# Query norms taken in the query projections instead of the attention loops

## The chip, the cores and the metric

The kernel runs on one core of a Trainium2 chip. The metric is the device time of one execution in microseconds (us); the median of several runs counts. The core's engines are TensorE (PE in the rows, its weight loads PEld), VectorE (DVE), ScalarE (ACT), GpSimd (POOL) and SyncE (SP), which issues most DMAs.

## The reference, cut to what matters

One layer of a streaming encoder for 1024 prompt tokens and 8 x 16 sample tokens, 1152 in all. Each query and key head of 64 numbers is divided by its root mean square before the scores:

```python
def rms_norm(x, w):
    y = x * lax.rsqrt(jnp.mean(x * x, axis=-1, keepdims=True) + EPS)
    return y * w

xn = rms_norm(x, norm_w)
h, gb, gc, q, k, v, g_conv, g_attn = jnp.split(xn @ w_in, SPLITS, axis=-1)
q = rms_norm(q.reshape(b, t, N_KV_HEADS, GROUP, HEAD_DIM), q_norm_w)
k = rms_norm(k.reshape(b, t, N_KV_HEADS, HEAD_DIM), k_norm_w)
...
s = jnp.einsum('bcqhgd,bckhd->bchgqk', q, k) * SCALE
s = jnp.where(valid, s, NEG_INF)
p = softmax(concat([s, sink]))[..., :-1]
o = jnp.einsum('bchgqk,bckhd->bcqhgd', p, v)
```

Behind the attention come a gated merge with the convolution branch, an output projection and a feed-forward block.

## The kernel before, in words

The kernel is written engine by engine, with semaphores placed by hand; each engine runs its instructions in the order in which they are written. There is no scheduler.

**Feature units.** Projections with transposed results (keys, queries, convolution branch, gates) are done in feature units (`feature_unit`, L1424): 128 features by 384 of the 1152 tokens, 24 matmuls (8 slices of the inner dimension, each as three products of rounded and low parts). A feature has three units, g = 0, 1, 2, each in PSUM bank g. `gemm_ready` counts finished units, and the eviction of a bank raises `bank_free[g]`, for which the unit three later waits. Weights come in slabs of 128 features: SP loads one, ScalarE rounds it (`split_hi`, L686), GpSimd subtracts the rounded part (`split_lo`, L505), TensorE waits for `w_lo`.

**Keys.** Two features, six units w = 0 to 5. ScalarE squares the bank into `S` (the tile `gate` in the rows, L761), TensorE multiplies the squares by a block matrix of ones in full float32, which is two instructions in the trace (`k_mean_square`, L1464, called as a hook ahead of slice 3 of the next unit, the last one outside a unit). ScalarE takes the root from bank 3 or 4 (`k_root`, L747, into `kr`, the tile `branch`), VectorE the reciprocal (L1052), and scales the bank into `kT` (L1054).

**Queries.** Eight features, in a hardware loop of two passes of four (L1505). ScalarE copies each bank into `O` (L782); nothing else is done to them. VectorE has no work here.

**Border.** TensorE transposes some small constants and the last keys (L1513 to L1518), VectorE copies them out (L1058 to L1062, `kout` last), ScalarE waits for `kout`, issues two stores and goes on with a slab and the exponentials.

**Attention.** A hardware loop of two passes (L1617), each of eight steps t and two more features. In a step, three units of the next projections run between three score blocks u: two of four prompt heads each, and one of the sample. For every step GpSimd stages rounded and low queries and keys (`stage`, L574) and also squares the queries (`sqst`, `sqs`). `s0` (L1525) sums these squares with four products of 128 x 2 and one of 128 x 1, and transposes a cache block; VectorE adds the epsilon (L1068), GpSimd raises to the power -1/2 (`rs`, L615). The factor enters the maximum of the scores (L1093) and as the scale of the exponentials (L819). `s0` of the next step stands in the middle of a step's third unit, that of step 0 ahead of a pass. `s1` makes scores, `s2` transposes probabilities, `s3` multiplies by the values. `s1` of a block waits for the exponentials of the block before (`exp_done`).

## Time and profile before

| | |
|---|---|
| median of 3 runs | 1735.15 us (1734.3 to 1735.35) |
| profiled execution | 1736.61 us, its span 1734.1 us |
| mean granted clock of TensorE | 0.994 |
| TensorE busy | 1694.2 us, 98% of the span |
| VectorE, ScalarE, GpSimd busy | 889.5, 655.0 and 886.8 us |
| chain that ended last | TensorE 82%, issue 9%, VectorE 4%, GpSimd 3%, ScalarE 1% |

Times in the trace count from the first instruction of the span. What the profile calls busy includes the pipelined end of a matmul, so the distance from start to start tells more of a matmul's cost than its duration. The key projections run from 48.7 to 78 us, the queries to 178 us, the two attention passes to 558 us.

### The profile page before, as it was taken

The numbers are of one execution on the slowest core, as the hardware profiler recorded it, in microseconds if no ns is written. First come the engines' busy times: TensorE is split into PE (matmuls) and PEld (weight loads), VectorE is DVE, ScalarE is ACT, GpSimd is POOL, SyncE is SP. The second block draws the span as 40 slices with busy tenths as digits, with TensorE's granted clock in tenths as the row PEclk, the third lists the DMA queues.
The fourth block names the chain that finished last, engine by engine and source line by source line (L and its number), as shares of the span: only waits on it lengthen the run. The fifth ranks groups of instructions, "written<-read, shape, count | busy, mean of one in ns | idle before, by whom it ended". The sixth has DMA issues, their size and how long they took to land.

```text
span 1734.1 us, 29442 instructions
## 1 busy us (share of the span) xinstructions
PE 1694.2 (98%) x10942; PEld 1598.9 (92%) x10942; DVE 889.5 (51%) x1548; ACT 655.0 (38%) x1382; POOL 886.8 (51%) x793
## 2 busy tenths in 40 slices
PE   7999999999999999999998999999979999999999
PEld 7999999989999999999886999999879999999998
DVE  5400465535554323312568766757766555565555
ACT  6221555535554211111116454454444333333331
POOL 3412555344552221212235887887887665666662
PEclk9999999999999999999999999999989999999999
DMA  5221111111111111113120333233323223222222
GB/s 172 52 45 48 40 35 35 30 32 43 34 37 36 37 44 43 41 44 145 51 85 25 98 98 113 83 105 116 98 80 116 81 91 97 74 74 74 91 80 85
DMA packets 143157, 121.68 MB, mean 70 GB/s; under 512 B 33202, under 2 KB 124750, under 8 KB 143024
## 3 DMA queue, kind: packets, MB, share of 16 engines
q1 hardware_dynamic: 130400, 115.89, 21.5%
q10 hardware_dynamic: 11984, 3.61, 0.9%
q8 instruction: 81, 1.33, 0.3%
q0 software_dynamic: 640, 0.43, 0.1%
q14 instruction: 52, 0.43, 0.1%
HBM read 114.58 MB, written 5.32 MB: 69 GB/s over the span
## 4 chain that ended last, share of the span: by engine, by line
PE 82%; issue 9%; DVE 4%; POOL 3%; ACT 1%; DMA 0%; SPq 0%; POOLq 0%; DVEq 0%; ACTq 0%
PE banks L1436 27%; PE banks L1721 27%; PE banks L1784 15%; PE banks L1663 4%; PE banks L1605 2%; PE banks L1587 2%; PE banks L1459 1%; POOL w_lo L506 1%; PE banks L1567 1%; PE banks L1612 1%; DVE xc_full L1265 1%; PE banks L1534 1%; DVE w_sums L1257 1%; DVE X L1289 0%; DVE xn_f L1029 0%
## 5 line engine op out<-in xcount | busy, mean ns | idle before, releaser
L1436 PE MATMUL banks<-x_hi,w_hi 128*128 128x384 f32 x1200 | 412.8, 344 | 0.0
L1436 PE MATMUL banks<-x_hi,w_lo 128*128 128x384 f32 x1200 | 402.5, 335 | 0.0
L1436 PE MATMUL banks<-x_lo,w_hi 128*128 128x384 f32 x1200 | 402.1, 335 | 0.0
L506 POOL TENSOR_TENSOR w_lo<-w_raw,w_hi 128x1024 fp32r<-128x1024 f32 x44 | 113.3, 2574 | 428.6 <-ACT w_hi L690 428.5
L1721 PE MATMUL banks<-xc_hi,ring_a 128*128 128x256 f32 (+1 forms) x1200 | 251.5, 299 | 9.6 <-ACT prod L960 5.6
L1436 PEld LDWEIGHTS banks<-x_hi,w_hi 128*128 128x128 f32 x1200 | 226.3, 189 | 5.1
L1436 PEld LDWEIGHTS banks<-x_lo,w_hi 128*128 128x128 f32 x1200 | 226.0, 188 | 0.8
L1436 PEld LDWEIGHTS banks<-x_hi,w_lo 128*128 128x128 f32 x1200 | 225.7, 188 | 0.0
L1721 PEld LDWEIGHTS banks<-xc_hi,ring_a 128*128 128x128 f32 x1200 | 199.2, 192 | 10.8 <-issue 5.0
L652 POOL TENSOR_TENSOR ring_a<-raw_f,ring_a 128x512 fp32r<-128x512 f32 x133 | 188.4, 1428 | 27.8 <-ACT ring_a L918 26.3
L1721 PE MATMUL banks<-xc_lo,ring_a 128*128 128x256 f32 (+1 forms) x600 | 179.1, 299 | 0.0
L1369 DVE TENSOR_TENSOR X<-banks,X 128x512 f32<-128x512 f32 x198 | 128.6, 684 | 40.8 <-PE banks L1784 40.8
L1784 PE MATMUL banks<-ring_a,h_act 128*128 128x512 f32 x618 | 143.7, 390 | 0.0
L1784 PEld LDWEIGHTS banks<-ring_a,h_act 128*128 128x128 f32 x618 | 115.0, 188 | 24.4 <-DVE X L1369 1.2
L1721 PE MATMUL banks<-xc_hi,ring_o 128*128 128x256 f32 (+1 forms) x640 | 134.7, 296 | 0.0
L652 POOL TENSOR_TENSOR ring_a<-w_sums,ring_a 128x512 fp32r<-128x512 f32 x63 | 87.8, 1394 | 83.7 <-ACT ring_a L918 83.7
L690 ACT ACTIVATE w_hi<-w_raw 128x1024 fp32r<-128x1024 f32 x60 | 63.4, 1057 | 153.3 <-PE banks L1436 89.8
L1721 PEld LDWEIGHTS banks<-xc_lo,ring_a 128*128 128x128 f32 x600 | 115.4, 192 | 0.4
L918 ACT ACTIVATE ring_a<-raw_f 128x512 fp32r<-128x512 f32 x133 | 81.8, 626 | 86.4 <-PE banks L1784 58.5
L1721 PEld LDWEIGHTS banks<-xc_hi,ring_o 128*128 128x128 f32 x640 | 105.7, 190 | 0.2
L819 ACT ACTIVATE probs<-banks,soft,rs 128x256 f32<-128x256 f32 x144 | 79.8, 562 | 63.7 <-DVE soft L1095 63.6
L652 POOL TENSOR_TENSOR ring_o<-raw_f,ring_o 128x512 fp32r<-128x512 f32 x66 | 95.7, 1459 | 8.4 <-ACT ring_o L918 7.9
(219 smaller groups left out, 3263.6 us busy)
## 6 DMA issues: line engine op xcount, KB each, us to landing
w_raw<-in_w_in SPq DMA_DIRECT2D x104, 256.0 KB, 3.2
raw_f<-in_w_gate SPq DMA_DIRECT2D x88, 256.0 KB, 3.7
raw_f<-in_w_up SPq DMA_DIRECT2D x88, 256.0 KB, 3.7
raw_f<-in_w_down SPq DMA_DIRECT2D x88, 256.0 KB, 3.6
X<-in_x_prompt SPq DMA_DIRECT2D x16, 512.0 KB, 8.6
w_raw<-in_w_out SPq DMA_DIRECT2D x16, 256.0 KB, 3.0
out_y_prompt<-X SPq DMA_DIRECT2D x16, 256.0 KB, 2.0
cache_v_twice<-in_cache_v ACTq DMA_DIRECT2D x34, 64.0 KB, 2.3
```

The costliest lines, as they stand in the source:

```text
L506: gp.tensor_tensor(ws[slab.slot][1][:, :], raw[slab.slot][:, :], ws[slab.slot][0][:, :].bitcast(F32), ALU.subtract).then_inc(w_lo, 1)
L652: gp.tensor_tensor(slot_view(n, 1), slot_source(n), slot_view(n, 0).bitcast(F32), ALU.subtract).then_inc(f_lo, 1)
L690: act.activation(ws[slab.slot][0][:, :], raw[slab.slot][:, :], ACT.Copy).then_inc(w_hi, 1)
L819: act.activation(p[:, h, :], scores[:, h, :], ACT.Exp, bias=soft[:, 2, h:h + 1], scale=scale, accum_out=soft[:, 4, h:h + 1])
L918: act.activation(slot_view(n, 0), slot_source(n), ACT.Copy).then_inc(f_hi, 1)
L1369: dve.tensor_tensor(x, banks[:, row_bank(n), :], x, ALU.add).then_inc(y_free, 1)
L1436: mm = pe.matmul(banks[:, bank, 0:G], ws[slot][w][:, kt * P:(kt + 1) * P], xs[x][:, kt, g * G:(g + 1) * G], start=(kt == 0 and n == 0), st ...
L1587: mm = pe.transpose(banks[:, 5 + k, h * P:(h + 1) * P], Pb[:, (3 * t + u) % 2, h, k * P:(k + 1) * P], ident[:, :])
L1605: mm = pe.matmul(banks[HD * e:HD * (e + 1), 7, s * P:(s + 1) * P], vst[:, par, k, HD * s:HD * (s + 1)], PT[:, k, 2 * s + e, :], start=(k = ...
L1663: mm = pe.matmul(banks[:, bank, :], acts[act_slot][:, k, x, t * P:(t + 1) * P], ws[slot][w][:, k * 512:(k + 1) * 512], start=(k == 0 and n ...
L1721: mm = pe.matmul(banks[:, bank, 0:nb], ring(n)[:, w, k * P:(k + 1) * P], xc[x][:, X_OF_PROD[j], k, 0:nb], start=(start and k == 0 and z == 0),
L1784: mm = pe.matmul(banks[:, row_bank(n), :], rows, ring(SLOT0[r] + 2 * hf + k)[:, w, :], start=(k == 0 and o == 0), stop=(k == 1 and o == 2))
```

## The change

The norms of the queries are taken as those of the keys are, at the eviction of each query unit. ScalarE squares the bank twice: in float32 into `S`, and rounded into `sq_split`. VectorE subtracts the rounded square from the full one (`head_low`). TensorE sums both with the rounded block matrix, two products in place of one in full float32 (`head_sums`, now ahead of slice 7 of the next unit, for keys and queries, the last one behind the border's transposes). ScalarE takes the root (`head_root`), VectorE the reciprocal and the product with the bank, which evicts it into `O` (`head_scale`). In the attention loops the squares, their sums, the power and the factors fall away.

```diff
+            gp.wait_ge(consts_made, 10)
+            gp.tensor_copy(blockones[:, :], ones_f[:, :]).then_inc(consts_made, 1)
...
             def stage(i, t):
-                    gp.wait_ge(s0_done, q)
...
-                for b in range(0, 4, 2):
-                    q_b = O[:, bass.ds(4 * i + b, 2), t * P:(t + 1) * P]
-                    gp.tensor_tensor(sqst[:, b:b + 2, :], q_b, q_b, ALU.mult)
...
-                q_bd = qs[:, par, :, :, :].rearrange("p s h c -> p (s h c)")
-                gp.tensor_tensor(sqs[:, :, :, :].rearrange("p s h c -> p (s h c)"), q_bd, q_bd, ALU.mult)\
-                    .then_inc(sq_staged, 1)
...
-                gp.wait_ge(s0_used, q + 1)
-                gp.tensor_tensor(rs[:, par, :], ms[:, par, :], neghalf[:, :], ALU.pow).then_inc(rs_ready, 1)
...
+            def head_squares(bank, w):
+
+                act.wait_ge(gemm_ready, w + 1)
+                if not isinstance(w, int) or w >= 2:
+                    act.wait_ge(h_ms, w - 1)
+                act.activation(S[:, bank[1], :], banks[:, bank[0], 0:G], ACT.Square)
+                act.activation(sq_split[:, bank[1], 0, :], banks[:, bank[0], 0:G], ACT.Square).then_inc(h_sq, 1)
+
+            def head_root(bank, w, f, scale, bias):
+
+                act.wait_ge(h_ms, w + 1)
+                if not isinstance(f, int) or f > 0:
+                    act.wait_ge(bank_free[bank[0]], f)
+                act.activation(kr[:, bank[0], :], banks[:, 3 + bank[1], 0:G], ACT.Sqrt, bias=bias, scale=scale).then_inc(h_sd, 1)
...
             for w in range(6):
+                head_squares((w % 3, w % 2), w)
+                head_root((w % 3, w % 2), w, w // 3, 1.0 / HD, eps[:, :])
                 if w == 2:
                     split_hi(Slab(4), "f", 0)
...
                 for j in range(4):
                     split_hi(Slab(Q_SLAB + j + 1, 4, i), "f", Q_FEAT + 4 * i + j - 1)
                     for g in range(NG):
-                        act.wait_ge(gemm_ready, 3 * (Q_FEAT + 4 * i + j) + g + 1)
-                        act.activation(O[:, bass.ds(4 * i + j, 1), g * G:(g + 1) * G].rearrange("p a c -> p (a c)"),
-                                       banks[:, g, 0:G], ACT.Copy).then_inc(bank_free[g], 1)
+                        bank, w = (g, (3 * j + g) % 2), 3 * (Q_FEAT + 4 * i + j) + g
+                        head_squares(bank, w)
+                        head_root(bank, w, Q_FEAT + 4 * i + j, 1.0, eps64[:, :])
...
-                    scale = rs[:, par, c:c + 1]
-                    act.activation(p[:, h, :], scores[:, h, :], ACT.Exp, bias=soft[:, 2, h:h + 1], scale=scale,
+                    act.activation(p[:, h, :], scores[:, h, :], ACT.Exp, bias=soft[:, 2, h:h + 1],
                                    accum_out=soft[:, 4, h:h + 1])
...
+            def head_low(bank, w):
+
+                dve.wait_ge(h_sq, w + 1)
+                dve.tensor_tensor(sq_split[:, bank[1], 1, :], S[:, bank[1], :], sq_split[:, bank[1], 0, :].bitcast(F32),
+                                  ALU.subtract).then_inc(h_lo_sq, 1)
+
+            def head_scale(bank, w, out, weight=None):
+
+                dve.wait_ge(h_sd, w + 1)
+                dve.reciprocal(kr[:, bank[0], :], kr[:, bank[0], :]).then_inc(h_rs, 1)
+                dve.wait_ge(h_rs, w + 1)
+                if weight is None:
+                    ins = dve.tensor_tensor(out, banks[:, bank[0], 0:G], kr[:, bank[0], :], ALU.mult)
+                else:
+                    ins = dve.scalar_tensor_tensor(out=out, in0=banks[:, bank[0], 0:G], scalar=weight, in1=kr[:, bank[0], :],
+                                                   op0=ALU.mult, op1=ALU.mult)
+                ins.then_inc(bank_free[bank[0]], 1)
+
             for w in range(6):
                 a, g = divmod(w, 3)
+                head_low((g, w % 2), w)
+                head_scale((g, w % 2), w, kT[:, a, P + g * G:P + (g + 1) * G], knw[:, :])
+            with dve.Fori(0, 2) as i:
+                for j in range(4):
+                    for g in range(NG):
+                        bank, w = (g, (3 * j + g) % 2), 3 * (Q_FEAT + 4 * i + j) + g
+                        head_low(bank, w)
+                        head_scale(bank, w, O[:, bass.ds(4 * i + j, 1), g * G:(g + 1) * G].rearrange("p a c -> p (a c)"))
...
-                dve.tensor_scalar(ms[:, par, :], banks[:, 7, 0:9], HD * EPS, None, ALU.add)
...
-                dve.wait_ge(rs_ready, STEPS * i + t + 1)
-                dve.wait_ge(soft_done, 6 * z + 1)
-                dve.tensor_tensor(st[1], st[0], r, ALU.mult).then_inc(soft_done, 1)
...
+            def head_sums(parity, w):
+
+                pe.wait_ge(h_lo_sq, w + 1)
+                if isinstance(w, int) and w < 2:
+                    pe.wait_ge(v_done, NT)
+                else:
+                    pe.wait_ge(h_sd, w - 1)
+                for z in range(2):
+                    mm = pe.matmul(banks[:, 3 + parity, 0:G], blockones[:, :], sq_split[:, parity, z, :], start=(z == 0),
+                                   stop=(z == 1), skip_group_check=True)
+                mm.then_inc(h_ms, 1)
...
-                    feature_unit(a, a or None, g, {3: lambda: k_mean_square(w - 1)} if w else {})
-            k_mean_square(5)
+                    feature_unit(a, a or None, g, {7: lambda: head_sums((w - 1) % 2, w - 1)} if w else {})
...
                     for g in range(NG):
-                        feature_unit(j % 2, Q_FEAT + 4 * i + j, g)
+                        w = 3 * (Q_FEAT + 4 * i + j) + g - 1
+                        feature_unit(j % 2, Q_FEAT + 4 * i + j, g, {7: lambda: head_sums((3 * j + g + 1) % 2, w)})
...
             mm.then_inc(kt_ready, 1)
+            head_sums(1, 3 * PAIR_FEAT - 1)
...
             def s0(i, t):
-                pe.wait_ge(sq_staged, q + 1)
...
-                for h in range(4):
-                    pe.matmul(banks[:, 7, 2 * h:2 * h + 2], sqst[:, h, :], ones2[:, :], start=True, stop=True)
-                pe.matmul(banks[:, 7, 8:9], sqs[:, :, :, :].rearrange("p s h c -> p (s h c)"), ones1[:, :],
-                          start=True, stop=True)
                 pe.transpose(banks[:, 7, P:2 * P], ck[:, par, :], ident[:, :]).then_inc(s0_done, 1)
...
             pe.wait_ge(masks_done, 21)
+            pe.wait_ge(h_sd, 3 * PAIR_FEAT)
```

Three places of the order of instructions. First VectorE, before, from the last key unit on; `k_sd` and `k_rs` are the semaphores of root and reciprocal:

```order
L1052 RECIPROCAL branch<-branch 128x384 [waits k_sd]
L1054 SCALAR_TENSOR_TENSOR kT<-banks,knw,branch 128x384 [waits k_rs]
L1058 COPY stT<-banks 128x128 [waits smallT]
L1059 TENSOR_SCALAR cwT<-banks 128x24
L1062 COPY branch<-banks 128x512 [waits kt_ready]
L1190 MEMSET u 128x2 [waits small_done]
```

The same place with the change; `head_sq` counts finished squares, `head_sd` roots, `head_rs` reciprocals. The rows from L1036 to L1045 recur for each of the twelve units of a pass:

```order
L1047 SCALAR_TENSOR_TENSOR kT<-banks,knw,branch 128x384 [waits head_rs]
L1055 UNCONDITIONAL_BRANCH
L1055 ISA
L1036 TENSOR_TENSOR sq_split<-gate,sq_split 128x384 [waits head_sq]
L1042 RECIPROCAL branch<-branch 128x384 [waits head_sd]
L1045 ISA [waits head_rs]
L1045 TENSOR_TENSOR O<-banks,branch 128x384
L1035 REGISTER_ALU
```

Between the keys' last scaling and the border's copies (now L1063 to L1067) there are 24 units of three VectorE operations each, and the wait for the reciprocal is an instruction of its own there.

Second TensorE, in a query unit with the change, from the last matmul of slice 6 on; `head_sq_lo` counts low squares. Before, only the L1436 rows stand here:

```order
L1436 MATMUL banks<-x_hi,w_lo 128x384
L1466 REGISTER_ALU
L1470 REGISTER_ALU [waits head_sq_lo]
L1472 MATMUL banks<-sq_split,blockones 128x384 [waits head_sd]
L1472 MATMUL banks<-sq_split,blockones 128x384
L1436 MATMUL banks<-x_hi,w_hi 128x384
L1436 MATMUL banks<-x_lo,w_hi 128x384
```

Three matmuls of the unit stand behind the pair that waits.

Third TensorE, in the third unit of the first attention step, before; `p_ready` counts blocks of probabilities:

```order
L1587 MATMUL banks<-ident,probs 128x128 [waits p_ready]
L1587 MATMUL banks<-ident,probs 128x128 x7
L1528 REGISTER_ALU
L1534 MATMUL banks<-ones,q_sq 128x2 [waits o_done,cache_in1,sq_staged]
L1534 MATMUL banks<-ones,q_sq 128x2 x3
L1535 MATMUL banks<-ones,q_sample_sq 128x1
L1537 MATMUL banks<-ident,cache_k_rows 128x128
L1436 MATMUL banks<-x_hi,w_hi 128x384
```

And with the change:

```order
L1582 MATMUL banks<-ident,probs 128x128 [waits p_ready]
L1582 MATMUL banks<-ident,probs 128x128 x7
L1532 MATMUL banks<-ident,cache_k_rows 128x128 [waits o_done,cache_in1]
L1436 MATMUL banks<-x_hi,w_hi 128x384
L1436 MATMUL banks<-x_lo,w_hi 128x384
```

The five sums are gone, the cache's transposition stays.

## Rows read from the trace of the kernel before

**Rows 1.** Stretches: length; busy us (instructions) of PE, PEld, DVE, ACT, POOL; granted clock; DMA

```profile
82.00:178.00 96.00, 96.00 (x556) 96.00 (x555) 0.41 (x1) 18.15 (x31) 25.08 (x19) 1.00 0.18 44
380.00:393.00 13.00, 10.56 (x72) 9.87 (x72) 5.02 (x12) 9.02 (x25) 9.96 (x17) 0.87 0.22 58
393.00:558.00 165.00, 164.31 (x1326) 154.42 (x1324) 93.48 (x222) 89.10 (x270) 74.24 (x112) 1.00 0.11 31
```

**Rows 2.** The chain that ended last, a key unit: start us, us, what

```profile
55.22 4.16 PE banks L1436 x24
```

**Rows 3.** Timeline of TensorE, key sums: start us, duration us, engine, line, operation

```profile
59.22 0.81 PE L1471 MATMUL banks<-gate,blockones 128*128 128x384 f32 x2
64.03 0.81 PE L1471 MATMUL banks<-gate,blockones 128*128 128x384 f32 x2
```

**Rows 4.** Timeline of ScalarE, the last key unit and the first query slab

```profile
77.09 0.49 ACT L761 ACTIVATE gate<-banks 128x384 f32<-128x384 f32 x1 [2.02 <-PE banks L1436]
78.58 0.58 ACT L753 ACTIVATE branch<-banks,eps 128x384 f32<-128x384 f32 x1 [1.00 <-PE banks L1471]
81.02 1.06 ACT L690 ACTIVATE w_hi<-w_raw 128x1024 fp32r<-128x1024 f32 x1 [1.85 <-issue]
```

**Rows 5.** Timeline of VectorE, the last key unit

```profile
79.20 2.55 DVE L1052 RECIPROCAL branch<-branch 128x384 f32<-128x384 f32 x1 [0.89 <-ACT branch L753]
81.79 0.62 DVE L1054 SCALAR_TENSOR_TENSOR kT<-banks,knw,branch 128x384 f32<-128x384 f32 x1
```

**Rows 6.** VectorE's groups of 384 elements: count, busy us, mean ns, idle before

```profile
L1052 DVE RECIPROCAL branch<-branch 128x384 f32<-128x384 f32 x6 | 15.3, 2553 | 21.8 <-ACT branch L753 21.8
...
L1181 DVE TENSOR_TENSOR O<-O,branch 128x384 f32 x24 | 14.1, 588 | 0.8
...
L1167 DVE TENSOR_TENSOR branch<-banks,branch 128x384 f32<-128x384 f32 x24 | 13.3, 555 | 31.5 <-PE banks L1436 31.5
...
L1054 DVE SCALAR_TENSOR_TENSOR kT<-banks,knw,branch 128x384 f32<-128x384 f32 x6 | 3.7, 618 | 0.2
```

**Rows 7.** Timeline of VectorE, a convolution; L1136 has its own waiting instruction ahead

```profile
599.37 0.62 DVE L1136 SCALAR_TENSOR_TENSOR branch<-u,cwT,branch 128x384 f32<-128x384 f32 x1 [0.15 <-DVE branch L1134]
```

**Rows 8.** Timeline of GpSimd, a query slab's low part

```profile
82.17 2.39 POOL L506 TENSOR_TENSOR w_lo<-w_raw,w_hi 128x1024 fp32r<-128x1024 f32 x1 [12.19 <-ACT w_hi L690]
```

**Rows 9.** Line 1136 alone: durations in ns, least, median, largest

```profile
L1136 DVE SCALAR_TENSOR_TENSOR branch<-u,cwT,branch x64: 339/619/2570, 214.4 to 785.7; 128x384 f32<-128x384 f32 x32, 128x256 f32<-128x256 f32 x16, 128x128 f32<-128x128 f32 x16
```

**Rows 10.** Timeline at the border to attention, three engines

```profile
179.30 0.69 DVE L1062 COPY branch<-banks 128x512 f32<-128x512 f32 x1 [0.20 <-PE banks L1518]
...
183.59 0.57 ACT L819 ACTIVATE probs<-banks,soft,rs 128x256 f32<-128x256 f32 x1
...
186.04 0.40 PE L1557 MATMUL banks<-mask,halves 64*128 64x256 bf16 x4 [0.20 <-ACT soft L822]
```

**Rows 11.** Timeline of TensorE in one attention step, second and third unit

```profile
232.33 1.03 PE L1587 MATMUL banks<-ident,probs 128*128 128x128 f32 x8
233.12 0.42 PE L1436 MATMUL banks<-x_hi,w_hi 128*128 128x384 f32 x1
...
239.49 1.04 PE L1587 MATMUL banks<-ident,probs 128*128 128x128 f32 x8
240.37 0.95 PE L1534 MATMUL banks<-ones,q_sq 128*128 128x2 f32 x8
...
241.46 0.42 PE L1436 MATMUL banks<-x_hi,w_hi 128*128 128x384 f32 x1
```

**Rows 12.** Timeline at the turn to the second attention pass

```profile
382.38 0.17 DVE L1068 TENSOR_SCALAR ms<-banks 128x9 f32<-128x9 f32 x1 [2.47 <-issue]
...
384.82 0.24 DVE L1093 TENSOR_TENSOR soft<-soft,rs 128x4 f32<-128x4 f32 x1 [0.88 <-POOL rs L615]
385.19 0.21 DVE L1095 SCALAR_TENSOR_TENSOR soft<-sinkb,soft 128x4 f32<-128x4 f32 x1
...
387.88 0.40 PE L1557 MATMUL banks<-mask,halves 64*128 64x256 bf16 x4 [2.44 <-ACT soft L822]
```

More of the change, by code:

```diff
@@ L230, in build @@
         ones2 = sb("ones2", [P, 2])
-        ones1 = sb("ones1", [P, 1])
+        eps64 = sb("eps64", [P, 1])
         tails = sb("tails", [P, KT, 2 + 2 * DEC_B])
@@ L275, in build @@
         v_ready, v_half_used, v_done = sem("v_ready"), sem("v_half_used"), sem("v_done")
-        k_ms, k_sd, k_rs = sem("k_ms"), sem("k_sd"), sem("k_rs")
+        h_sq, h_lo_sq = sem("head_sq"), sem("head_sq_lo")
+        h_ms, h_sd, h_rs = sem("head_ms"), sem("head_sd"), sem("head_rs")
         kt_ready, kout_done = sem("kt_ready"), sem("kout_done")
         pads_done, masks_done = sem("pads_done"), sem("masks_done")
-        qs_staged, sq_staged, k_step = sem("qs_staged"), sem("sq_staged"), sem("k_step")
+        k_step = sem("k_step")
         qk_staged, v_staged = sem("qk_staged"), sem("v_staged")
-        s0_done, s0_used, rs_ready = sem("s0_done"), sem("s0_used"), sem("rs_ready")
+        s0_done, s0_used = sem("s0_done"), sem("s0_used")
         s1_done, s2_done, s3_done = sem("scores_done"), sem("probsT_done"), sem("pv_done")
@@ L593, in stage @@
                     own = ones2[:, s:s + 1].broadcast_to([P, 4 * DEC_T]).rearrange("p (h c) -> p h c", h=4)
-                    gp.tensor_tensor(qs[:, par, s, :, :], q_s, own, ALU.mult).then_inc(qs_staged, 1)
-                gp.wait_ge(qs_staged, 2 * q + 2)
-                q_bd = qs[:, par, :, :, :].rearrange("p s h c -> p (s h c)")
-                gp.tensor_tensor(sqs[:, :, :, :].rearrange("p s h c -> p (s h c)"), q_bd, q_bd, ALU.mult)\
-                    .then_inc(sq_staged, 1)
+                    gp.tensor_tensor(qs[:, par, s, :, :], q_s, own, ALU.mult)
                 for dst in (k_hi[:, par, :], k_full[:, :]):
@@ L1048, in _ @@
             dve.wait_ge(const_in, 16 * 15)
+            def head_low(bank, w):
[12 more added lines that the diff above has]
+                ins.then_inc(bank_free[bank[0]], 1)
             for w in range(6):
                 a, g = divmod(w, 3)
-                dve.wait_ge(k_sd, w + 1)
-                dve.reciprocal(kr[:, w % 3, :], kr[:, w % 3, :]).then_inc(k_rs, 1)
-                dve.wait_ge(k_rs, w + 1)
-                dve.scalar_tensor_tensor(out=kT[:, a, P + g * G:P + (g + 1) * G], in0=banks[:, g, 0:G], scalar=knw[:, :],
-                                         in1=kr[:, w % 3, :], op0=ALU.mult, op1=ALU.mult).then_inc(bank_free[g], 1)
+                head_low((g, w % 2), w)
[6 more added lines that the diff above has]
+                        head_scale(bank, w, O[:, bass.ds(4 * i + j, 1), g * G:(g + 1) * G].rearrange("p a c -> p (a c)"))
             dve.wait_ge(smallT, 2)
@@ L1086, in softmax_bias @@
                 else:
-                    r, sink = rs[:, par, 8:9], sinkS[:, bass.ds(i, 1)]
+                    sink = sinkS[:, bass.ds(i, 1)]
                     st = [soft[:, k, 0:1] for k in range(4)]
@@ L1105, in denominator @@
                 dve.tensor_tensor(soft[:, 6, 0:n], soft[:, 4, 0:n], soft[:, 5, 0:n], ALU.add).then_inc(soft_done, 1)
-                dve.wait_ge(soft_done, 6 * z + 5)
+                dve.wait_ge(soft_done, 5 * z + 4)
                 dve.reciprocal(soft[:, 6, 0:n], soft[:, 6, 0:n]).then_inc(soft_done, 1)
@@ L1462, in v_unit @@
                 return mm
-            def k_mean_square(w):
-                pe.wait_ge(sq_done, 1 + NT + w + 1)
-                if w < 2:
+            def head_sums(parity, w):
+                pe.wait_ge(h_lo_sq, w + 1)
+                if isinstance(w, int) and w < 2:
                     pe.wait_ge(v_done, NT)
                 else:
-                    pe.wait_ge(k_sd, w - 1)
-                pe.matmul(banks[:, 3 + w % 2, 0:G], blockones[:, :], S[:, w % 2, :], start=True, stop=True)\
-                    .then_inc(k_ms, 1)
+                    pe.wait_ge(h_sd, w - 1)
[3 more added lines that the diff above has]
+                mm.then_inc(h_ms, 1)
             norm_transpose(0)
```

50 lines of the change are left out of this document (16 added, 34 removed).

## Prediction

> **What bounds the kernel now.** I began with busy time by stretch. In the query projections (82 to 178 us) TensorE is busy 96.00 of 96.00 us, and in an attention loop (393 to 558 us) 164.31 of 165.00 us; the other engines are under 60% busy in either [rows 1]. So time there is TensorE's own work, and what the change takes from it or adds to it counts fully, as long as no wait takes its place. The one stretch in which TensorE is not full is the turn from the first attention loop pass to the second (380 to 393 us): 10.56 of 13.00 us, with the granted clock at 0.87 instead of 1.00 [rows 1].
>
> Next I took the unit of work. One feature unit, 24 matmuls of 384 columns, takes 4.16 us [rows 2], 0.173 us a matmul. A key unit with its sum of squares recurs every 64.03 - 59.22 = 4.81 us [rows 3], so one unrounded sum costs 4.81 - 4.16 = 0.65 us. A rounded product of the same shape is priced like the matmuls around it, 0.173 us; a pair 0.35 us. A query unit with its pair thus needs 4.16 + 0.35 = **4.51 us** of TensorE.
>
> Then the chain that a norm runs through, by the timelines of the three engines, since this chain now runs 24 times more.
>
> **The new chain, step by step.** On VectorE the order is: low square of unit w, reciprocal of w, scaling of w, low square of w+1. TensorE's pair for w+1 needs the low square of w+1; the root needs the pair. So one pair waits for the whole chain of the one before, and the chain's length is the least time from unit to unit:
>
> - Release of the pair to start of the root. The one sum that stands outside a unit shows it: its square ends at 77.09 + 0.49 = 77.58, the root starts at 78.58 [rows 3, 4], 1.00 us with an unrounded sum of 0.65. With a pair of 0.35: 0.70 us.
> - Root 0.58 us; 79.16 to 79.20 hand-over 0.04 [rows 4, 5].
> - Reciprocal of 384 elements: 2.55 us, six times alike [rows 6]. This is the term that decides.
> - Scaling: keys 0.62 + 0.04 us [rows 5, 6]; queries, a product with PSUM, 0.56 us [rows 6]. Ahead of the query's scaling stands a separate waiting instruction (the ISA row of the order). Where one stands ahead of a dependent operation today, VectorE idles 0.15 us [rows 7]: 0.71 us.
> - Low square, two SBUF operands: 0.56 us, between the 0.555 and 0.588 of like groups [rows 6].
>
> Keys: 0.70 + 0.58 + 0.04 + 2.55 + 0.66 + 0.56 = 5.09 us. Queries: 0.70 + 0.58 + 0.04 + 2.55 + 0.71 + 0.56 = **5.14 us**, longer than 4.51. TensorE will wait some 0.6 us in each query unit, in the middle of the unit, ahead of its last three matmuls. The place of the pair does not matter then; the chain's length does. Three banks are enough: the scaling of w ends some 4.6 us after its pair is released, and bank w is wanted by unit w+3, 6 us after it.
>
> Two extra delays. ScalarE splits the next slab right behind the root of a feature's last unit (1.05 us, from 1.28 after the release), GpSimd subtracts from 2.4 to 4.8 (2.39 us [rows 8]), and the low square is due at 4.6. A two-operand VectorE instruction that met such a split took 2570 ns at worst against a median of 619 [rows 9], so it waits for the split's end: 0.2 us, 8 times, 1.6 us. Behind the last key root ScalarE first issues the cache loads: today the slab split starts 81.02 - 78.58 = 2.44 us after that root starts [rows 4]. Then the squares of the first query unit end 5.1 us after the release, the split on GpSimd runs from 4.3 to 6.7, and the low square ends at 7.25 instead of 5.09: 2.16 us, once. The Trainium skill (SBUF — State Buffer, section "SBUF: two separate sides") says that whichever of a VectorE instruction with two SBUF inputs and a GpSimd one comes first keeps the shared ports to its end. By that rule these 3.8 us are paid in full, and VectorE's squares could in turn delay the splits; without it the total would be 3.8 us less. The 2570 ns agree with the rule.
>
> Now the sum. The first pair: before, the sum of w=1 stands at 59.22, that of w=0 4.81 earlier; it moves 12 matmuls later, 59.22 - 4.81 + 12 x 0.173 = 56.5. Its chain is 5.0 us: w=1 is released at 61.5. To w=5: 4 x 5.09 = 20.4, 81.9. To w=6: 5.09 + 2.16, 89.1. To w=29: 23 x 5.14 = 118.2 and 8 x 0.2: **208.9**.
>
> **The border to attention.** VectorE does the scaling of w=29 (ends 4.6 us after its release) ahead of the small copies that the change leaves behind it (1.1 us, kout last): 5.7. ScalarE waits for kout, issues two stores, loads its table, splits a slab and starts the exponentials: 183.59 - 179.99 = 3.60 us after kout today [rows 10]. The second score block follows 186.04 - 183.59 = 2.45 us later. So that block starts at 208.9 + 5.7 + 3.6 + 2.45 = 220.7, where it stood at 186.04: **+34.7 us**. TensorE waits twice there, some 3 us for the last low square and some 5 us for the exponentials.
>
> **Attention.** Removed: per step four sums of 128 x 2, one of 128 x 1. In a unit with them, the transposes start at 239.49 and the unit goes on at 241.46, 1.97 us; in one without, 232.33 to 233.12, 0.79 us [rows 11]. The transposition of the cache stays, an eighth of 0.79. Saved: 1.97 - 0.79 - 0.10 = 1.07 us, 14 times (seven steps in each pass): **-15.0 us**. The two first steps lie in the border sums. The squares and the power on GpSimd and one product on VectorE go too, but TensorE does not wait for them except at the second pass: VectorE waits there 0.88 us for the power, multiplies (384.82 to 385.19) and before that reads the sums (0.08) [rows 12]; the rest of the chain up to 387.88 is the same: **-1.3 us**.
>
> **Clock.** After the 2.44 us wait at 387.88 [rows 12] the granted clock of the 13 us is 0.87 [rows 1], 0.13 x 13 = 1.7 us lost, the lower of the two levels (1.2 GHz) for a quarter of it. The waits at the first border are longer, so I add one such fall: **+1.7 us**. It could be none or two.
>
> ScalarE has two squares and a root, 1.5 us, where it had one copy of 0.49, with a unit of 5.1 us to do it in. The weight slabs are split 4.8 us after the pair and wanted two units later; the loads on SP follow the splits with the same slack. These I cost at nothing. One more GpSimd copy at the start hides behind the first load.
>
> Sum: +34.7 - 15.0 - 1.3 + 1.7 = **+20.1 us**. The profiled execution took 1736.6 us, 1.5 above the median of 1735.15, so 1735.2 + 20.1 = **1755 us**.
>
> **Bounds.** Each 0.1 us of the chain is 2.8 us. Without the 0.11 of the separate wait and with operations that start under the end of the one before: -0.2, so -5.6. With the register instructions that also stand ahead of the pair, as dear as the one on VectorE, and the low square at 0.588: +0.2, +5.6. The holds: 0 to 3.8. VectorE and ScalarE idle some 2.5 us at the attention loop's turn [rows 12]; the projections' loop, new on VectorE, may show this at its entry and its turn: 0 to +5. Clock: 0 to 3.4. Not all fall on one side: **1744 to 1768**.
>
> **Rivals.**
> 1. *Code stalls lengthen the chain.* The loop's entry and turn cost 2.5 us each on VectorE, where nothing hides them: 1755 + 5 = 1760. For it the idle 2.47 us at 382.38 [rows 12]; against it that this loop's body is far shorter. Chance 0.12.
> 2. *The chain fits under the unit; faster.* The mechanism is TensorE's own work: it decides if the chain is below 4.51 us, which asks for a reciprocal under 1.9 us or a low square that does not wait behind the scaling. Then: keys 6 x (0.35 - 0.65) = -1.8 and -0.6 for the sum outside a unit; queries 24 x 0.35 = +8.3; border some +5.6; attention -16.3; with no fall of the clock -4.8: 1730. Against it six equal reciprocals [rows 6]. Chance 0.06.
> 3. *The change doesn't shorten attention.* If the sums hid waits for the exponentials, the 15.0 us stay: 1770. Against it 0.69 us of idle time in 165 [rows 1]. Chance 0.06.
> The forecast as summed: 0.76.
>
> Faster or slower means by over 0.2%, 3.5 us, about what a measurement can tell. Rival 2 is mostly faster: 0.06, with 0.05 for no change (a shorter chain than any bound above); slower 0.89.
>
> **What would show it.** Waits of TensorE for the low square, some 0.6 us, in nearly every query unit; pairs 5.1 us apart; the last pair near 209 us, the second score block near 221; a step of attention 1.07 us shorter. Pairs 4.5 us apart, with no such waits, would prove the forecast wrong.

## The result, and the profile after

The changed kernel takes **1748.86 us** (median of four runs, 1748.03 to 1750.69); the kernel before took 1735.25 us (four runs) beside it. The ratio is 1.0082, with a 95% interval from 1.0069 to 1.0094: 0.8% slower, 13.6 us. Forecast were 1755 us and +20.1; the sign, the mechanism and the range held, and the time forecast was 6 us too long. The profiled execution took 1750.69 us with a span of 1748.9, 14.8 more than the span before; the working below goes by these spans.

The page of the changed kernel, part 1 (busy time of each engine), first: TensorE has as much work as before, VectorE 66 us more, GpSimd 54 us less. None of these tells where the 14.8 us are.

```profile
PE 1694.3 (97%) x10830; PEld 1591.7 (91%) x10830; DVE 955.8 (55%) x1562; ACT 664.2 (38%) x1436; POOL 832.8 (48%) x729
```

The waits of TensorE tell it: total, times, longest, of the changed kernel.

```profile
PE banks L1472 <- DVE sq_split L1036: 13.8, 28, 3.0
...
PE banks L1552 <- ACT soft L806: 4.6, 2, 2.3
...
PE banks L1532 <- ACT branch L745: 1.0, 1, 1.0
...
PE banks L1532 <- issue: 0.4, 1, 0.4
```

Line 1472 is the pair of sums, line 1036 the low square: TensorE waited for it in 28 of 30 units. In the stretch of [rows 1] TensorE is now busy 88.13 of 96.00 us instead of 96.00 (windows, columns as there):

```profile
82.00:178.00 96.00, 88.13 (x471) 82.76 (x472) 66.45 (x54) 30.69 (x60) 14.35 (x6) 0.98 0.15 35
```

One turn of the chain, from the pair of one unit to the pair of the next, by the timelines of TensorE, ScalarE and VectorE:

```profile
110.79 0.62 PE L1472 MATMUL banks<-sq_split,blockones 128*128 128x384 f32 x2 [0.27 <-DVE sq_split L1036]
111.45 0.58 ACT L745 ACTIVATE branch<-banks,eps 128x384 f32<-128x384 f32 x1 [3.66 <-PE banks L1472]
112.06 2.55 DVE L1042 RECIPROCAL branch<-branch 128x384 f32<-128x384 f32 x1 [1.33 <-ACT branch L745]
114.76 0.56 DVE L1045 TENSOR_TENSOR O<-banks,branch 128x384 f32 x1
115.23 0.55 DVE L1036 TENSOR_TENSOR sq_split<-gate,sq_split 128x384 fp32r<-128x384 f32 x1
115.92 0.61 PE L1472 MATMUL banks<-sq_split,blockones 128*128 128x384 f32 x2 [0.32 <-DVE sq_split L1036]
```

From 110.79 to 115.92 are 5.13 us: 0.66 to the start of the root, 0.61 to that of the reciprocal, 2.70 to the scaling, 0.47 to the low square, 0.69 to the next pair. The units before and after it are 5.06 and 5.20 us long, and so on to the last pair at 208.04 us; the forecast had 5.14 and 208.9.

Behind the last key unit, TensorE and GpSimd, where the cache loads make the split late:

```profile
82.06 0.61 PE L1472 MATMUL banks<-sq_split,blockones 128*128 128x384 f32 x2 [0.27 <-DVE sq_split L1036]
89.33 0.61 PE L1472 MATMUL banks<-sq_split,blockones 128*128 128x384 f32 x2 [2.48 <-DVE sq_split L1036]
95.52 0.51 PE L1472 MATMUL banks<-sq_split,blockones 128*128 128x384 f32 x2
```
```profile
86.45 2.34 POOL L503 TENSOR_TENSOR w_lo<-w_raw,w_hi 128x1024 fp32r<-128x1024 f32 x1 [13.84 <-ACT w_hi L675]
```

The first distance is 7.27 us (forecast 5.09 + 2.16 = 7.25). The second is 6.19 with no wait in it: the granted clock fell, to 0.66 in the mean of the five microseconds from 90 (windows of the changed kernel):

```profile
90.00:95.00 5.00, 5.00 (x22) 5.00 (x21) 3.57 (x3) 1.44 (x3) 0.00 (x0) 0.66 0.49 105
```

The border, to be read beside [rows 10], and the second turn, beside [rows 12] (timelines of three engines):

```profile
208.04 0.62 PE L1472 MATMUL banks<-sq_split,blockones 128*128 128x384 f32 x2 [3.04 <-DVE sq_split L1036]
...
212.77 0.68 DVE L1067 COPY branch<-banks 128x512 f32<-128x512 f32 x1
...
217.06 0.46 ACT L803 ACTIVATE probs<-banks,soft 128x256 f32<-128x256 f32 x1
...
219.12 0.40 PE L1552 MATMUL banks<-mask,halves 64*128 64x256 bf16 x4 [2.29 <-ACT soft L806]
...
412.70 0.40 PE L1552 MATMUL banks<-mask,halves 64*128 64x256 bf16 x4 [2.34 <-ACT soft L806]
```

The second score block starts at 219.12, 33.1 us later than at 186.04 [rows 10]. At the second turn it starts at 412.70, only 24.8 later than at 387.88 [rows 12].

An attention step, as [rows 11]: its third unit stops for 272.46 - 271.56 = 0.90 us, where it stopped 1.97.

```profile
271.56 0.71 PE L1582 MATMUL banks<-ident,probs 128*128 128x128 f32 x5
...
272.43 0.27 PE L1532 MATMUL banks<-ident,cache_k_rows 128*128 128x128 f32 x1
272.46 0.42 PE L1436 MATMUL banks<-x_hi,w_hi 128*128 128x384 f32 x1
```

For the attention loops as a whole, the last group of products with values of the first pass, the first of the second pass, and its last, in the kernel before and in the changed one:

```profile
350.66 1.09 PE L1605 MATMUL banks<-probsT,v_stage 128*64 128x128 f32 x16
...
395.76 1.09 PE L1605 MATMUL banks<-probsT,v_stage 128*64 128x128 f32 x16
...
554.09 1.09 PE L1605 MATMUL banks<-probsT,v_stage 128*64 128x128 f32 x16
```
```profile
376.91 1.09 PE L1600 MATMUL banks<-probsT,v_stage 128*64 128x128 f32 x16
...
418.99 1.09 PE L1600 MATMUL banks<-probsT,v_stage 128*64 128x128 f32 x16
...
568.95 1.09 PE L1600 MATMUL banks<-probsT,v_stage 128*64 128x128 f32 x16
```

The changed kernel is 26.3 us behind at the first, 23.2 at the second, 14.9 at the third, and 14.8 at the end. So the loss lies ahead of the second score block but for 1.5 us of low clock just behind it, and from that block on the changed kernel gives back 18.3 us.

### The profile page after: what moved, and what is told of

Read it like the earlier page. It is cut to its first block, busy times and chain, and to the rows that moved or that the text cites. A ratio compares the mean times of both kernels' runs of the same rounds, so it can differ in the third digit from the quotient of the medians.

```text
span 1748.9 us, 29256 instructions
## 1 busy us (share of the span) xinstructions
PE 1694.3 (97%) x10830; PEld 1591.7 (91%) x10830; DVE 955.8 (55%) x1562; ACT 664.2 (38%) x1436; POOL 832.8 (48%) x729
## 4 chain that ended last, share of the span: by engine, by line
PE 85%; DVE 9%; issue 2%; ACT 2%; DMA 0%; ACTq 0%; SPq 0%; POOL 0%; DVEq 0%
PE banks L1436 29%; PE banks L1717 27%; PE banks L1780 15%; PE banks L1659 4%; DVE branch L1042 4%; PE banks L1600 2%; PE banks L1582 2%; PE banks L1459 1%; PE banks L1562 1%; PE banks L1472 1%; DVE sq_split L1036 1%; ACT branch L745 1%; PE banks L1607 1%; DVE xc_full L1265 1%; PE banks L1571 0%
## 5 line engine op out<-in xcount | busy, mean ns | idle before, releaser
L1436 PE MATMUL banks<-x_hi,w_hi 128*128 128x384 f32 x1200 | 412.1, 343 | 0.0
L1436 PE MATMUL banks<-x_hi,w_lo 128*128 128x384 f32 x1200 | 403.3, 336 | 0.0
L1436 PE MATMUL banks<-x_lo,w_hi 128*128 128x384 f32 x1200 | 402.8, 336 | 0.0
L1436 PEld LDWEIGHTS banks<-x_hi,w_hi 128*128 128x128 f32 x1200 | 226.6, 189 | 4.5 <-issue 0.4
L1436 PEld LDWEIGHTS banks<-x_lo,w_hi 128*128 128x128 f32 x1200 | 226.7, 189 | 0.0
L1436 PEld LDWEIGHTS banks<-x_hi,w_lo 128*128 128x128 f32 x1200 | 226.2, 189 | 0.0
L511 POOL TENSOR_TENSOR w_lo<-w_raw,w_hi 128x256 fp32r<-128x256 f32 x64 | 45.0, 733 | 170.3 <-ACT w_hi L675 170.3
L1042 DVE RECIPROCAL branch<-branch 128x384 f32<-128x384 f32 x30 | 76.6, 2553 | 43.6 <-ACT branch L745 43.6
```

Of the source, the lines that this page charges most:

```text
L511: ins = gp.tensor_tensor(ws[slab.slot][1][:, part], raw[slab.slot][:, part], ws[slab.slot][0][:, part].bitcast(F32), ALU.subtract)
L1042: dve.reciprocal(kr[:, bank[0], :], kr[:, bank[0], :]).then_inc(h_rs, 1)
L1436: mm = pe.matmul(banks[:, bank, 0:G], ws[slot][w][:, kt * P:(kt + 1) * P], xs[x][:, kt, g * G:(g + 1) * G], start=(kt == 0 and n == 0), st ...
```

## The experiments

Theory A is the forecast's: a norm's chain runs through VectorE, the low square of the next unit stands behind the scaling, and the chain's length (5.1 us) sets the distance of the units, not TensorE's work (4.51). Theory B: TensorE's own columns set it, because a pair costs more than 0.35 us. Theory C: the units are not it, but the border and the clock.

### The low square ahead of the scaling

```diff
                 dve.reciprocal(kr[:, bank[0], :], kr[:, bank[0], :]).then_inc(h_rs, 1)
+                if w + 1 < 3 * PAIR_FEAT:
+                    head_low(((w + 1) % 3, (w + 1) % 2), w + 1)
                 dve.wait_ge(h_rs, w + 1)
...
-            with dve.Fori(0, 2) as i:
...
+            head_low((0, 0), 0)
+            for w in range(3 * PAIR_FEAT):
+                head_out(w)
```

> Edit: VectorE takes the low square of unit w+1 between the reciprocal and the scaling of unit w (its loop is written out for that). Theory A (one serial chain over VectorE, with the scaling and the separate wait in it, sets the pace): the chain loses the scaling and its wait, 5.12 - 0.56 - 0.1 = about 4.5 us, as long as TensorE's own 4.51; pairs 4.5 to 4.6 us apart inside a feature, about 4.9 across a feature's border (the low square then falls under GpSimd's split); 16 x 0.57 + 8 x 0.2 + 5 x 0.5 = 13 to 14 us less than the changed kernel: 1735 us (1732 to 1739). Theory B (TensorE's own columns set the 5.1 us, a pair costs more than 0.35): the order on VectorE does not matter, pairs stay 5.1 apart, 1749. Theory C (the loss is the border and the clock, not the units): 1747 to 1749.

Measured: 1738.83 us (eight runs, 1736.08 to 1740.57), ratio to before 1.0021 (1.0010 to 1.0032): 10.0 us below the changed kernel by medians, and 14.3 by the two profiled executions (1736.35 and 1750.69), of which 12.6 stand at the last pair (195.44 for 208.04). Pairs, and the low square that meets GpSimd's split, on TensorE, VectorE and GpSimd:

```profile
91.49 0.51 PE L1474 MATMUL banks<-sq_split,blockones 128*128 128x384 f32 x2
96.00 0.51 PE L1474 MATMUL banks<-sq_split,blockones 128*128 128x384 f32 x2
101.10 0.62 PE L1474 MATMUL banks<-sq_split,blockones 128*128 128x384 f32 x2 [0.42 <-DVE sq_split L1036]
```
```profile
98.15 2.40 POOL L503 TENSOR_TENSOR w_lo<-w_raw,w_hi 128x1024 fp32r<-128x1024 f32 x1 [11.82 <-ACT w_hi L675]
...
99.63 1.34 DVE L1036 TENSOR_TENSOR sq_split<-gate,sq_split 128x384 fp32r<-128x384 f32 x1
```

Inside a feature the pairs are 4.51 us apart, or 4.61 to 4.67 right behind a wait, and TensorE does not wait; across a feature's border they are 5.10 apart. Theory A holds (at the border it had 4.9), B falls: the unit with its pair is TensorE's 4.16 + 0.35. C falls too, since the gain lies in the units.

### The norms' chain without its reciprocal

```diff
-                dve.reciprocal(kr[:, bank[0], :], kr[:, bank[0], :]).then_inc(h_rs, 1)
-                dve.wait_ge(h_rs, w + 1)
```

> The changed kernel in its own order, with the reciprocal left out of all 30 norms (keys and queries are multiplied by the root). Theory A: the chain is 5.12 - 2.59 = 2.5 us, TensorE sets 4.51 a unit; holds as with the low square first (5.1 and 4.64 across a feature's border, 7.1 behind the last key unit); the last pair 1.5 us and the exponentials 2 us earlier than there: 1735 us (1732 to 1738), 14 us below the changed kernel. Theory B (TensorE's own columns): 1747 to 1749.

Measured: 1731.72 us (ten runs, 1730.35 to 1734.29), 17.1 below the changed kernel. Pairs are 4.51 or 4.62 to 4.64 us apart inside a feature and 5.10 across a border, as with the low square first. With the order of the changed kernel kept and 2.59 us taken out (from root to scaling are 0.72 us, where they were 3.31), the chain fits under the unit: its length was the cost, and the reciprocal its largest link. The time is just below the range given: the wait behind the last key unit fell to 1.63 us, and the last pair came 2.59 us after the one before it.

### Without the holds

```diff
                 for j in range(4):
+                    gp.wait_ge(h_lo_sq, 3 * (Q_FEAT + 4 * i + j) + 1)
                     split_lo(Slab(Q_SLAB + j + 1, 4, i))
...
-                    split_hi(Slab(Q_SLAB + j + 1, 4, i), "f", Q_FEAT + 4 * i + j - 1)
                     for g in range(NG):
                         bank, w = (g, (3 * j + g) % 2), 3 * (Q_FEAT + 4 * i + j) + g
                         head_squares(bank, w)
+                        if g == 0:
+                            split_hi(Slab(Q_SLAB + j + 1, 4, i), "f", Q_FEAT + 4 * i + j - 1)
```

The first query slab is split behind the fourth key unit's squares in the same way, and `cache_loads(0, 0)` stands behind the fifth key unit's. First on top of the low square ahead of the scaling:

> Edit, on top of the low square ahead of the scaling: ScalarE splits the next slab behind the squares of a feature's first unit (not ahead of them), GpSimd waits for that unit's low square before its part of the split, and the cache loads are issued two key units earlier. Theory (across a feature's border the low square stands under GpSimd's split, 1.34 us in place of 0.49, and ScalarE's loads make this 2.5 us once): pairs 4.51 apart across the borders too, where 5.10 and 4.64 stand now: 8 x 0.72 = 5.8, one key border 0.6, and 7.1 - 4.5 = 2.6 behind the last key unit: 9 us less, 1730 us (1727.5 to 1732). Rival (the wait at the border is ScalarE's split ahead of the squares or the next slab, not the ports): only the 2.6 us or none come back, 1736 to 1739.

Measured: 1729.19 us (nine runs, 1726.15 to 1732.60), ratio to before 0.9968 (0.9958 to 0.9978). Between 56.58 and 182.77 us there are 28 distances of 4.50 or 4.51 us and no other; TensorE waits for a low square once, behind the border's transposes. Waits, and the windows of the projections:

```profile
PE banks L1476 <- DVE sq_split L1038: 2.3, 1, 2.3
```
```profile
83.00:178.00 95.00, 95.00 (x550) 95.00 (x549) 72.37 (x65) 36.31 (x70) 16.75 (x7) 1.00 0.17 39
```

The edit moves ScalarE's half of the split, GpSimd's half and the cache loads together, so the time alone doesn't tell which of them counted. The rows with the low square first do: ScalarE's squares ended at 98.84, the low square started at 99.63, right behind the reciprocal, and took 1.34 us instead of 0.49 while the split on GpSimd ran from 98.15 to 100.55. So that split held it; and behind the last key unit it held a low square for 2.05 us, since the cache loads had put the split late. The rule cited in the prediction (the Trainium skill, SBUF — State Buffer, section "SBUF: two separate sides") agrees: the low square ended at 100.97, about its own length behind the split's end.

The same edit on the changed kernel in its own order of VectorE:

> The changed kernel in its own order on VectorE, with the slab split, GpSimd's wait and the cache loads placed as in the run without holds. Theory: the chain stays, pairs 5.1 apart, since the holds cost 8 x 0.09 and 2.2 us once (and the fall of the clock behind that long wait, 1 to 1.7 us): 1745.5 us (1743.5 to 1747.5). Rival (the clock falls elsewhere instead, and the low square needs 0.64 us at the borders anyway): 1748.

Measured: 1747.88 us (five runs, 1745.48 to 1749.85), 1.0 below the changed kernel, with runs that overlap: as a time, inconclusive, just above the range given and at the rival's 1748. Place by place the theory holds for the pairs and the holds. The query pairs stay 5.03 to 5.13 apart, the last stands at 203.67 (208.04 in the changed kernel) and the second score block at 214.77, 4.4 us earlier. Behind it, this execution loses 3.5 us again, as the rival's first half has it (the clock falls elsewhere instead), and the windows show where: a lower granted clock at the second turn and in the feed-forward part that the edit doesn't touch. Of this run, and of the same stretches in the changed kernel:

```profile
400.00:420.00 20.00, 16.83 (x120) 15.66 (x121) 9.08 (x17) 11.98 (x35) 7.43 (x13) 0.91 0.15 40
1265.00:1315.00 50.00, 39.46 (x231) 35.50 (x230) 34.52 (x49) 24.25 (x45) 41.79 (x29) 0.83 0.28 90
```
```profile
404.00:424.00 20.00, 17.28 (x135) 15.83 (x134) 7.84 (x18) 11.85 (x35) 7.45 (x13) 1.00 0.15 40
1265.00:1315.00 50.00, 39.47 (x244) 35.69 (x243) 36.21 (x49) 24.45 (x45) 41.46 (x29) 0.90 0.26 87
```

### Attention alone

```diff
-                        head_squares(bank, w)
-                        head_root(bank, w, Q_FEAT + 4 * i + j, 1.0, eps64[:, :])
+                        act.activation(O[:, bass.ds(4 * i + j, 1), g * G:(g + 1) * G].rearrange("p a c -> p (a c)"),
+                                       banks[:, g, 0:G], ACT.Copy).then_inc(bank_free[g], 1)
```

> The attention part alone: the query projections leave out the norm of the queries (no squares, no sums, no root, no scaling; ScalarE copies the bank out as in the kernel before), and the attention loops stay as changed, without sums. Theory A (the change gives its gain in attention and loses it in the projections): 1735.2 - 15.0 - 1.7 (four short stops of TensorE that the sums brought) - 1.2 to 2.9 (second turn, with or without the fall of the clock) = 1716 us (1713 to 1719), second score block near 186. Rival: the loops are no shorter without the sums than the wait of the exponentials allows, 1725 or more.

Measured: 1722.50 us (four runs, 1722.04 to 1724.36), 13.1 below before and 6.5 above what was expected. Of the miss 4.6 us lie ahead of attention: the second score block stands at 190.66, not near 186. The keys, with two rounded sums, run through the same chain (pairs 4.89 to 5.14 us apart where the unrounded sums stood 4.81 apart [rows 3]), and the last key's pair, outside a unit, waits 3.85 us for its low square:

```profile
76.54 0.62 PE L1466 MATMUL banks<-sq_split,blockones 128*128 128x384 f32 x2 [0.21 <-DVE sq_split L1036]
81.54 0.69 PE L1466 MATMUL banks<-sq_split,blockones 128*128 128x384 f32 x2 [3.85 <-DVE sq_split L1036]
...
190.66 0.39 PE L1545 MATMUL banks<-mask,halves 64*128 64x256 bf16 x4 [0.69 <-ACT soft L806]
```

From the second score block to the end of the span this kernel takes 1720.3 - 190.66 = 1529.6 us, the changed one 1748.9 - 219.12 = 1529.8, the one before 1734.1 - 186.04 = 1548.1. So from there on, the kernel without the sums is 18.3 to 18.4 us shorter, alone as in the whole change. That the two agree so closely is partly luck: up to the last product with values it is 19.3 us here (539.44 - 190.66 against 554.09 - 186.04) and 18.2 in the changed kernel, which loses 1.5 to the clock just behind its second score block; and both contain the fall of the clock at the turn of the kernel before, 1.6 us.

### The small copies earlier

```diff
+            for w in range(3 * PAIR_FEAT):
+                head_low((w % 3, w % 2), w)
+                if w == 3 * PAIR_FEAT - 1:
+                    small_copies()
+                head_out(w)
```

> Edit: the three small copies ahead of attention (kout the last) stand on VectorE ahead of the last unit's reciprocal, where it waits 1.3 us for the root, not behind its scaling; VectorE's loop is written out for that and otherwise in the changed kernel's order. Theory A: ScalarE is released by kout some 4 us earlier, the exponentials then wait for the first row maxima: they start 2.5 to 3 us earlier, and TensorE's wait of 2.3 us ahead of the second score block ends: 1.5 to 3 us less than the changed kernel, 1746.5 us (1745 to 1748); pairs stay 5.1 us apart. Rival (the written-out loop alone changes the pace, by code loading): pairs at another distance than 5.12, 1750 or more.

Measured: 1744.43 us (five runs, 1741.64 to 1744.80), 4.4 below the changed kernel, and 0.6 below the range given. The last pair is 3.4 us earlier (204.59), of which the written-out loop is one part: with constants in place of registers the scaling's wait is no instruction of its own. VectorE:

```profile
109.99 2.55 DVE L1050 RECIPROCAL branch<-branch 128x384 f32<-128x384 f32 x1 [1.32 <-ACT branch L745]
112.58 0.56 DVE L1053 TENSOR_TENSOR O<-banks,branch 128x384 f32<-128x384 f32 x1
```

From reciprocal to scaling are 2.59 us, where the changed kernel has 2.70: 0.11, the forecast's price of that instruction. Another 1.25 us is the fall of the clock at 90 us, which this execution doesn't have (that unit takes 4.94 us, not 6.19). From last pair to second score block (213.36) are 8.8 us instead of 11.1.

On top of the low square ahead of the scaling and of the run without holds:

> Edit, on top of all that: the three small copies stand ahead of the last unit's reciprocal. Theory: TensorE's wait ahead of the second score block (2.1 us with the low square first) ends, the exponentials start 2.5 us earlier: 1727.5 us (1725 to 1730), below the kernel before at 1735.5. Rival (table load and split of ScalarE end last anyway): under 1 us, 1729 to 1731.

Measured: 1727.97 us (five runs, 1724.58 to 1729.07), ratio to before 0.9955 (0.9941 to 0.9968). The exponentials start at 193.47 instead of 195.86, 2.4 us earlier, and TensorE doesn't wait for them; but the second score block gained only 1.0 us (196.93 against 197.92), since the first attention unit ran at a low clock. The difference to the run without this edit, 1.2 us, can't be told from none.

### TensorE kept at work where it waits

```diff
             mm.then_inc(kt_ready, 1)
...
+            fill(12, 0, G)
             head_sums(1, 3 * PAIR_FEAT - 1)
+            fill(5, 0, G)
...
                         feature_unit(t % 2, f, u, {4: middle})
+                        if (t, u) == (0, 0):
+                            pe.wait_ge(kout_done, 1)
+                            fill(12, 0, G, 5)
```

`fill` computes products that nothing reads. The first two lines alone:

> Edit, on top of the run with all three changes (1728.0 us): TensorE computes 12 products of 384 columns into an unused bank while it waits for the last low square (2.29 us there), and 5 more while it waits for the last root (0.96 us); nothing reads them. Theory (the granted clock falls to half behind TensorE's own idle time at the border): the half-speed stretches at 185 to 195 us go, the first attention unit takes 4.2 us and not 6, and the second score block starts when the exponentials let it, at 195.5 in place of 196.9: 1726.5 us (1724.5 to 1728.5). Rival (the clock falls there whatever TensorE does, or the added products delay the last pair): second score block at 197 or later, 1728 to 1730.

With the last lines too:

> Edit, on top of the border filled: 12 more such products stand in both attention loop passes between the first unit and the second score block, where TensorE waits some 2 us for the exponentials. Theory: no fall of the clock there either (one of 3.4 us, 1.7 us lost, stands at 390 in the profile of the run with all three): 1725.5 us (1723.5 to 1727.5). Rival (the fall there comes in some executions whatever TensorE does, and the products end later than the wait): 1727 to 1730.

Measured: 1727.44 us (1725.87 to 1727.80) and 1727.86 (1726.37 to 1728.56), five runs each; ratios to before 0.9947 (0.9933 to 0.9960) and 0.9953 (0.9939 to 0.9966). Against 1727.97 without them no gain in time can be told, and the second lies above the range given (1723.5 to 1727.5), in the rival's. The clock does at the border what the theory says. Border windows of the run with all three edits, then with the border filled:

```profile
184.00:187.00 3.00, 0.71 (x6) 0.47 (x5) 3.00 (x3) 0.67 (x2) 2.14 (x5) 1.00 0.00 0
187.00:196.00 9.00, 8.04 (x39) 7.22 (x40) 7.25 (x13) 5.02 (x13) 4.01 (x8) 0.62 0.09 30
```
```profile
184.00:187.00 3.00, 2.94 (x18) 2.56 (x17) 2.88 (x2) 0.90 (x3) 2.38 (x5) 1.00 0.01 3
187.00:196.00 9.00, 7.44 (x54) 6.54 (x54) 7.39 (x13) 4.95 (x12) 3.77 (x7) 1.00 0.09 30
```

With TensorE idle for 2.29 us the granted clock of the next 9 us is 0.62, near the lower level of 1.2 GHz; with TensorE at work it stays 1.00. The second score block then starts at 195.79 (expected 195.5) instead of 196.93, when the exponentials are done. At the second turn likewise, with the border alone filled and with both:

```profile
384.00:388.00 4.00, 1.58 (x11) 1.26 (x11) 1.92 (x5) 3.84 (x11) 2.03 (x3) 1.00 0.01 2
388.00:394.00 6.00, 6.00 (x39) 5.74 (x39) 3.01 (x6) 4.10 (x14) 5.40 (x11) 0.72 0.44 123
```
```profile
385.00:389.00 4.00, 3.34 (x22) 3.02 (x22) 2.43 (x4) 3.05 (x10) 2.90 (x5) 1.00 0.01 2
389.00:395.00 6.00, 6.00 (x48) 5.83 (x48) 4.47 (x8) 4.30 (x15) 4.58 (x9) 1.00 0.44 120
```

Filled, the turn takes 388.98 - 380.76 = 8.22 us from its first to its second score block, unfilled 387.91 - 380.01 = 7.90: the products end later than the wait did, as the rival has it, and what the clock gives back goes to them.

## Why the prediction was right, and where its size was off

**The chain** held link by link. Forecast 5.14 us, measured 5.13 in the unit shown: pair to root 0.66 for 0.70, root and hand-over 0.61 for 0.62, reciprocal with the separate wait 2.70 for 2.55 + 0.15, scaling and low square together 1.16 for 0.56 + 0.56. The other units inside a feature take 5.03 to 5.13, some 0.05 less than forecast in the mean. The waits in TensorE's list are shorter than the 0.6 us given as a sign (0.3 in the mean of the 26 ordinary ones): the pipelined end of the matmul ahead counts as busy. From start to start a unit lost 5.13 - 4.51 = 0.62. That the chain and not TensorE sets the pace is shown twice, by the order alone (4.51 to 4.67 us inside a feature) and by the reciprocal alone.

**The holds.** The one behind the last key unit was 2.16 us in the forecast; the trace has 7.27 us for that unit and 5.07 in the run with the holds moved, 2.20. The others were over-sized: eight of 0.2 us, where seven stand in the trace (the first of the eight splits is the one behind the last key unit) and a border's unit takes 5.20 us with the split and 5.12 without, so 0.08; the low square there takes 0.64 us for 0.55. From the first query pair to the last the holds were thus 1.0 us too much and the chain 1.2; a fall of the clock in the same stretch (6.19 us for 5.1), not in the sum, took 1.1 back. That the last pair stands at 208.04 for 208.9 is in part luck.

**The border** was forecast at +34.7 us and measured at +33.1. Beside the 0.9 us of the last pair: scaling and copies end 5.4 us after that pair for 5.7, and 2.06 us for 2.45 from the exponentials' start to the score block, because an exponential without a scale vector takes 0.46 us where it took 0.57 [rows 10]. The step assumed that ScalarE's work there stays as it is; the diff takes an operand from it. TensorE's second wait is 2.29 us, not some 5: the granted clock is 0.66 from 209 to 214, and the slow score block and unit fill part of the wait, at no cost.

**Attention** was -15.0 us and came to -15.0 for the 14 steps: 1.97 - 0.90 = 1.07 each. Missing in the sum were four short stops of TensorE ahead of its products with values, which the waits of the kernel before list and the changed kernel's don't:

```profile
PE banks L1605 <- issue: 1.4, 4, 0.3
```

At each the distance to the changed kernel shrinks by 0.4 us beyond the steps; together 1.7 us.

**The second pass** was -1.3 us and measured -3.0 (26.3 us late ahead of the turn, 23.2 behind it). To the second score block the turn is 1.4 us shorter without sums and power, about as worked out. The other 1.6 us, behind that block, are the term that was wrong: "After the 2.44 us wait at 387.88 [rows 12] the granted clock of the 13 us is 0.87 [rows 1], 0.13 x 13 = 1.7 us lost" was taken for a loss that both kernels have. The changed kernel waits there almost as long (2.34 us) and its clock doesn't fall in that execution (1.00 in the window from 404, above). That is chance as far as the runs show: at such a wait the clock fell in five of ten profiles.

**The clock** at the border was +1.7 us. The distance between the kernels grows from 33.1 us at the second score block to 34.6 at the first products with values (226.95 against 192.33), 1.5 us; the clock fell twice there, once inside the wait, and once at 90 us.

The sum by these steps: 33.1 + 1.5 - 15.0 - 1.7 - 3.0 = 14.9 us, and the spans differ by 14.8. Of the 5.3 us that the forecast had too much, the border is 1.6, the clock there 0.2, the short stops 1.7, the second turn 1.7.

**The rivals.** Code stalls at the new loop's entry and turn would have shown as units longer by 2.5 us, which the trace doesn't have; against the loop written out for the early copies (4.93, 5.01 and 5.20 us) it costs 0.07 us a unit in the mean, by the separate wait, and at its entry 7.27 - 7.00 = 0.27 us. The chain under the unit, faster than before, did not come in this order, but its mechanism is real: with a low square that does not wait behind the scaling, the rival's own condition, the units took 4.51 us, and its 1730 us were measured as 1729.2, with the holds moved too. That attention would not shorten is refuted by the 1.07 us of each step.

What the change does is thus sound, and its order was the loss: rounded norms in the projections cost 8.3 us of TensorE's columns (24 x 0.35) and what follows gives 18.3 back (1.6 of it the clock at the turn), if the chain of one unit is not closed through VectorE into the next. The three versions with all edits, 1727.4 to 1728.0 us, are 0.5% faster than the kernel before.

Open remains what a cheaper operation than reciprocal and product would give (a run with one division in place of both gave no time), and how to use the TensorE time at the border for the first attention unit, which would need both loops in another order.

## What to carry to other kernels

When a step is moved into a loop whose main engine is full, add up the chain from one iteration to the next as well as each engine's work: the longer of the two is the loop's pace. Here VectorE was busy 70% of the time and still set the pace, because an operation that the next iteration needs early stood in its queue behind one that nobody waits for; one instruction moved, and the chain lost its last links. Look then for two-operand operations of VectorE that fall under a long GpSimd instruction, and let GpSimd start just behind them.

## What the runs showed of the hardware

- **The granted clock falls behind TensorE's own waits, but not each time.** Behind waits of 1.7 to 2.6 us at the second turn it fell in five of the ten profiles that have such a wait (0.72 over 6 us in the kernel before, in the run with all three edits and in the one with the border filled), and not in the other five, the changed kernel's among them. At the border, all six profiles with a wait of 2.28 to 3.04 us for the last low square show a fall just behind it, the one with 0.69 us (the reciprocal left out) none, and the two in which TensorE was kept at work none. At the turn only one profile has it kept at work; its 1.00 could be chance. What decides at the turn is open.
- **Executions of one kernel differ with it.** The nine runs without holds lie between 1726.15 us (mean granted clock 0.994) and 1732.60 (0.990); of the eight with the low square first, 1736.35 had 0.994 and 1740.57 had 0.991. An effect of 1 us is below that, which is why two edits that show in the trace do not show in the time.
- **A reciprocal of 384 elements runs beside GpSimd's split without delay**: 2.55 us in all 30 of the changed kernel, eight of them beside a split; it has one operand. The low square with two took 1.34 and 2.05 us there, for 0.49 to 0.55 alone.
- **A separate waiting instruction costs.** VectorE's separate waiting instruction ahead of each query scaling was 0.11 us, and with the loop written out it was gone.
